# Seven-product feed-forward for a second group of rows, two products to a PSUM bank, its sums on GpSimd

### Which function is being tuned?

```python
def conv_ffn(h, hist, w_up, w_conv, b_conv, w_down):
    a, gate = jnp.split(h @ w_up, 2, axis=-1)          # 1024 -> 2 * 2816
    t = a.shape[1]
    ext = jnp.concatenate([hist.astype(a.dtype), a], axis=1)
    conv = b_conv
    for j in range(CONV_W):
        conv = conv + ext[:, j:j + t] * w_conv[j]
    return (jax.nn.silu(conv) * gate) @ w_down, ext[:, t:]

for l in range(DEPTH):
    ...                                                # mixers of layer l
    h, fc = conv_ffn(rmsnorm(xp, norm2[l]), hist0, ffn_up[l], ffn_conv_w[l], ffn_conv_b[l], ffn_down[l])
    xp = xp + h
```

### Which lines change?

Blocks 2 to 21 of F01 take the seven-product form. Products now go two to a bank and turn, in the order P1 P2, P6 P7, P5 P3, P4; this holds for F11 too. In F01 all sums of the products are on GpSimd (in F11 they stay on VectorE). Its scratch (the sums T2 to T4 and three products) is the half of `xT` of h = 0, which is stored in DRAM early in P10 and loaded again near the end of F01; these two transfers come from code that is in the kernel before and not used there (`put_aside`, `load_again`).

```diff
-SEVEN = {(1, 1): range(1, NF - 1)}
+SEVEN = {(0, 1): range(2, NF), (1, 1): range(1, NF - 1)}
...
+SEQ = (tuple((x,) for x in PRODUCTS), (PRODUCTS[0:2], PRODUCTS[2:4], PRODUCTS[4:6], PRODUCTS[6:7]))
...
-ON_POOL = ()
+ON_POOL = {(0, 1)}
...
-                for i in range(len(PRODUCTS)):
+                for i in range(len(SEQ[h])):
                     _turn("s", l, h, n, i, load=("u", l, h, n, 0))
...
-    return 3 if t.kind == "t" else 6.65 * wide if t.kind == "s" else ...
+    return 3 if t.kind == "t" else 6.65 * wide * len(SEQ[t.h][t.p]) if t.kind == "s" else ...
...
+            for name in [x.name for x in SEQ[t.h][t.p]]:          # add_products, on VectorE or GpSimd
+                if name in ("P6", "P7", "P3", "P4"):
+                    lane.wait_ge(s_ea, t.g0 + 1)
+                if name == "P6":
+                    eng.tensor_tensor(u2, u2, p1, ALU.add).then_inc(s_fix, 1)
+                    into_a(c0, p1, 0)
+                elif name == "P7":
+                    lane.wait_ge(s_fix, fixed + 1)
+                    eng.tensor_tensor(u3, u3, u2, ALU.add).then_inc(s_fix, 1)
+                elif name == "P3":
+                    into_a(c1, g, c1)
+                    lane.wait_ge(s_fix, fixed + 4)
+                    into_a(c1, u2, 0)
+                elif name == "P4":
+                    lane.wait_ge(s_fix, fixed + 4)
+                    eng.tensor_tensor(g0, g0, u3, ALU.add).then_inc(s_fix, 1)
+                    eng.tensor_tensor(g1, g1, u3, ALU.add).then_inc(s_fix, 1)
...
-            return k + (3 if t.kind == "s" else 2 if TURNS[k].kind == "s" and t.p < 3 else 1)
+            return k + ((2 if t.h else TANH) if t.kind == "s" else 2 if TURNS[k].kind == "s" and t.p < 3 else 1)
...
                     bank_free(pe, t.g0)
-                    ws, xs, cw = w_block(t, x.s), x_block(t.l, t.h, x.t), GRP[t.h][0][1]
-                    for i in range(4):
-                        mm = nc.tensor.matmul(PS[:, dbank(t.g0), 0:cw], ws[:, P * i:P * i + P], xs[:, i, :], start=(i == 0), stop=(i == 3))
+                    for y, x in enumerate(SEQ[t.h][t.p]):
+                        if x.s in S_ORDER:
+                            pe.wait_ge(s_ws, 4 * B + S_ORDER.index(x.s) + 1)
+                        if x.t in T_ORDER:
+                            pe.wait_ge(s_xs, 4 * list(SEVEN).index((t.l, t.h)) + T_ORDER.index(x.t) + 1)
+                        ws, xs = w_block(t, x.s), x_block(t.l, t.h, x.t)
+                        for i in range(4):
+                            mm = nc.tensor.matmul(PS[:, dbank(t.g0), y * cw:(y + 1) * cw], ws[:, P * i:P * i + P], xs[:, i, :], start=(i == 0), stop=(i == 3))
                     mm.then_inc(s_mm, 1)
...
+                    for y, x in enumerate(SEQ[t.h][t.p]):         # ScalarE: one copy out of the bank per product
+                        name, src = x.name, PS[:, dbank(t.g0), y * cw:(y + 1) * cw]
+                        if name in ("P1", "P6", "P7"):
+                            act.wait_ge(s_xs, 4 * list(SEVEN).index((t.l, t.h)) + 1)
+                            act.wait_ge(s_fix, max(0, len(U_ORDER) * (B - 1) + {"P1": 2, "P6": 5, "P7": 7}[name]))
...
-                    if name == "P2":
+                    if "P2" in names:
                         pool.wait_ge(s_mm, t.g0 + 1)
                         weight_sum(BLOCK_Q[t.q], "S4", "A12", "S2", ALU.subtract)
-                    elif name == "P7" and next_block is not None:
+                    elif "P7" in names and next_block is not None:
                         first_sums(next_block)
-                    elif name == "P3" and next_block is not None:
+                    elif "P3" in names and next_block is not None:
                         weight_sum(next_block, "S1", "A21", "A22", ALU.add)
```

More of the change, by code:

```diff
@@ L200, in group_of @@
 def group_of(block, name):
-    return TURNS[LAST[("s",) + BLOCKS[block] + ([x.name for x in PRODUCTS].index(name),)]].g0
+    l, h, n = BLOCKS[block]
+    return TURNS[LAST["s", l, h, n, [any(x.name == name for x in xs) for xs in SEQ[h]].index(True)]].g0
 TILE_DONE = [max(t.g0 + t.ng for t in TURNS if t.q == q) for q in range(len(TILES))]
@@ L358, in turn_time @@
         return 4 if t.p else 2
-    return 3 if t.kind == "t" else 6.65 * wide if t.kind == "s" else 13.3 * wide * (5.5 / 8 if t.kind == "dn" else 1)
+    return 3 if t.kind == "t" else 6.65 * wide * len(SEQ[t.h][t.p]) if t.kind == "s" else 13.3 * wide * (5.5 / 8 if t.kind == "dn" else 1)
 def step_times(kind, m):
@@ L615, in add_products @@
             p1, u2, u3 = (part_of(t, i) for i in range(3))
-            name = PRODUCTS[t.p].name
             def into_a(c, x, x0):
@@ L622, in into_a @@
                 ins.then_inc(s_fix, 1)
[L624 to L639, removed]
+            for name in [x.name for x in SEQ[t.h][t.p]]:
[15 more added lines that the diff above has]
+                    eng.tensor_tensor(g1, g1, u3, ALU.add).then_inc(s_fix, 1)
         def tanh_turn(t, l, h, n):
             k = UP_END[l, h, n]
-            return k + (3 if t.kind == "s" else 2 if TURNS[k].kind == "s" and t.p < 3 else 1)
+            return k + ((2 if t.h else TANH) if t.kind == "s" else 2 if TURNS[k].kind == "s" and t.p < 3 else 1)
         def product_turn(t, l, h, n):
@@ L904, in dense_tensor @@
                     weights_in(pe, t.q)
-                    x, B = PRODUCTS[t.p], BLOCKS.index((t.l, t.h, t.n))
+                    B, cw = BLOCKS.index((t.l, t.h, t.n)), GRP[t.h][0][1]
                     pe.wait_ge(s_xn, KD * (norm_of(k) + 1))
[L907 to L910, removed]
                     bank_free(pe, t.g0)
-                    ws, xs, cw = w_block(t, x.s), x_block(t.l, t.h, x.t), GRP[t.h][0][1]
-                    for i in range(4):
-                        mm = nc.tensor.matmul(PS[:, dbank(t.g0), 0:cw], ws[:, P * i:P * i + P], xs[:, i, :], start=(i == 0), stop=(i == 3))
+                    for y, x in enumerate(SEQ[t.h][t.p]):
[6 more added lines that the diff above has]
+                            mm = nc.tensor.matmul(PS[:, dbank(t.g0), y * cw:(y + 1) * cw], ws[:, P * i:P * i + P], xs[:, i, :], start=(i == 0), stop=(i == 3))
                     mm.then_inc(s_mm, 1)
@@ L1201, in dense_scalar @@
                     (c0, cw), (c1, _) = GRP[t.h]
[L1202 to L1216, removed]
+                    n = t.n % 2
@@ new lines, in dense_scalar @@
+                    for y, x in enumerate(SEQ[t.h][t.p]):
[3 more added lines that the diff above has]
+                            act.wait_ge(s_fix, max(0, len(U_ORDER) * (B - 1) + {"P1": 2, "P6": 5, "P7": 7}[name]))
+                        else:
+                            act.wait_ge(s_h, max(0, U - 1))
+                        act.wait_ge(s_mm, t.g0 + 1)
+                        if name in ("P2", "P3"):
+                            for c, w, gap in a_cols(t, c0 if name == "P2" else c1, cw):
+                                at = c - (c0 if name == "P2" else c1)
+                                ins = nc.scalar.activation(ab[:, n, gap + c:gap + c + w], src[:, at:at + w], ACT.Copy)
+                        else:
+                            dst = {"P1": part_of(t, 0), "P6": part_of(t, 1), "P7": part_of(t, 2), "P5": gb[:, n, c1:c1 + cw],
+                                   "P4": gb[:, n, c0:c0 + cw]}[name]
+                            ins = nc.scalar.activation(dst, src, ACT.Copy)
@@ L1217, in dense_scalar @@
                     ins.then_inc(s_ea, 1)
-                    if t.p == len(PRODUCTS) - 1:
+                    if t.p == len(SEQ[t.h]) - 1:
                         pending = (t.l, t.h, t.n, U)
@@ L1549, in dense_vector @@
                     add_products(dve, nc.vector, t)
-                if t.kind == "g" and t.j == 1 or t.kind == "s" and PRODUCTS[t.p].name == "P3":
+                if t.kind == "g" and t.j == 1 or t.kind == "s" and k == UP_END[t.l, t.h, t.n] - 1:
                     n, s = t.n, t.n % 2
@@ L1838, in pool_program @@
                 if t.kind == "s":
-                    name = PRODUCTS[t.p].name
+                    names = [x.name for x in SEQ[t.h][t.p]]
                     if (t.l, t.h) in ON_POOL:
                         add_products(pool, nc.gpsimd, t)
-                    if name == "P2":
+                    if "P2" in names:
                         pool.wait_ge(s_mm, t.g0 + 1)
                         weight_sum(BLOCK_Q[t.q], "S4", "A12", "S2", ALU.subtract)
-                    elif name == "P7" and next_block is not None:
+                    elif "P7" in names and next_block is not None:
                         first_sums(next_block)
-                    elif name == "P3" and next_block is not None:
+                    elif "P3" in names and next_block is not None:
                         weight_sum(next_block, "S1", "A21", "A22", ALU.add)
```

### Where does the old version spend its time?

One profiled execution on the slowest core, in us unless ns is written; L12 is line 12 of the kernel. 1 busy time (PEld: TensorE's weight loads), 2 busy tenths in 40 slices (PEclk: granted clock), 3 DMA queues, 4 the chain that ended last, 5 costly groups with the idle time before them and its releaser, 6 DMA issues. The chain is left out here.

```text
span 3929.5 us, 54494 instructions
## 1 busy us (share of the span) xinstructions
PE 3692.2 (94%) x21676; PEld 2935.9 (75%) x21676; DVE 2321.4 (59%) x4713; ACT 1128.6 (29%) x2672; POOL 758.1 (19%) x812
## 2 busy tenths in 40 slices
PE   7997899999999999999999998999989999899998
PEld 5765577787877667778767787887766777688887
DVE  1664566498963664549556554488955565554542
ACT  1124333211124442321234332111134443322221
POOL 2300220301101232220100015312000101453334
PEclk9998899999999999999999999999999999999999
DMA  4331223412212222342312123343221212342223
GB/s 146 97 113 58 83 90 95 137 52 78 84 51 75 69 88 84 105 124 81 96 63 73 60 66 116 114 115 110 73 80 40 77 38 67 87 145 86 65 82 96
DMA packets 151606, 339.55 MB, mean 86 GB/s; under 512 B 30184, under 2 KB 68648, under 8 KB 138040
## 3 DMA queue, kind: packets, MB, share of 16 engines
q1 hardware_dynamic: 91576, 291.04, 23.7%
q10 hardware_dynamic: 59776, 45.02, 3.9%
HBM read 299.33 MB, written 36.68 MB: 86 GB/s over the span
## 5 line engine op out<-in xcount | busy, mean ns | idle before, releaser
L901 PE MATMUL PS<-xn,wring 128*128 128x272 f32 (+1 forms) x7168 | 1682.0, 394 | 33.9 <-DVE xn L1527 11.7
L901 PEld LDWEIGHTS PS<-xn,wring 128*128 128x128 f32 x7168 | 1374.8, 194 | 298.4 <-issue 37.4
L1859 POOL TENSOR_TENSOR xT<-xT,res 128x272 f32<-128x272 f32 (+1 forms) x320 | 253.9, 795 | 2302.9 <-ACT res L1184 2254.8
L901 PE MATMUL PS<-dense,wring 128*128 128x256 f32 (+1 forms) x2816 | 662.7, 394 | 11.9 <-DVE dense L1509 6.3
L901 PEld LDWEIGHTS PS<-dense,wring 128*128 128x128 f32 x2816 | 537.6, 194 | 111.5 <-issue 10.9
L1604 DVE MAX8 top<-scr 128x8 f32<-128x384 f32 (+6 forms) x418 | 367.4, 879 | 12.2
L1605 DVE MATCH_REPLACE8 scr<-top,scr 128x384 f32<-128x384 f32 (+6 forms) x418 | 359.9, 861 | 0.0
L1184 ACT ACTIVATE res<-PS 128x272 f32<-128x272 f32 (+1 forms) x320 | 123.2, 387 | 587.0 <-PE PS L901 565.4
L922 PE MATMUL PS<-wring,xn 128*128 128x256 f32 (+1 forms) x1152 | 267.9, 392 | 4.0 <-ACT dense L1198 4.0
L922 PEld LDWEIGHTS PS<-wring,xn 128*128 128x128 f32 (+1 forms) x1152 | 213.1, 187 | 53.6 <-issue 8.8
L901 PE MATMUL PS<-catT,wring 128*128 128x272 f32 (+1 forms) x1024 | 231.5, 387 | 5.3 <-issue 2.7
(11 more groups left out here) (199 smaller groups left out, 4113.2 us busy)
## 6 DMA issues: line engine op xcount, KB each, us to landing
wring<-in_wu SPq DMA_DIRECT2D x88, 1024.0 KB, 4.9
wring<-in_wf SPq DMA_DIRECT2D x88, 512.0 KB, 3.7
wring<-in_wo SPq DMA_DIRECT2D x64, 512.0 KB, 3.7
wring<-in_wd SPq DMA_DIRECT2D x96, 320.0 KB, 2.9
wring<-in_wd SPq DMA_DIRECT2D x64, 384.0 KB, 3.1
wring<-in_wn SPq DMA_DIRECT2D x16, 1024.0 KB, 5.3
kv<-out_projT ACTq DMA_DIRECT2D x48, 256.0 KB, 4.1
out_projT<-dense SPq DMA_DIRECT2D x40, 272.0 KB
```

The source lines that it names most:

```text
L901: mm = nc.tensor.matmul(PS[:, dbank(t.g0), 0:cw], wtile(t.q, i), rhs, start=(kk == a), stop=(kk == b - 1))
L1859: nc.gpsimd.tensor_tensor(x, x, res[:, i % NRES, 0:cw], ALU.add).then_inc(s_res, 1)
```

### How fast was the old version?

| | us |
|---|---|
| median of three runs | 3944.47 |
| lowest, highest | 3930.16, 3952.78 |
| the profiled execution | 3931.35 |
| its span | 3929.5 |
| PE busy in it | 3692.2 (94%) |
| DVE busy | 2321.4 (59%) |
| ACT busy | 1128.6 (29%) |
| POOL (GpSimd) busy | 758.1 (19%) |

### What did the forecast say?

The prediction took TensorE to bound the kernel where the change acts; -34.4 + 8 + 10 + 4 = -12 us gave 3932 us, with a range of 3905 to 3966 us.

### What happened to the run time?

Run time went up by 1.5%.

| | before | after |
|---|---|---|
| median, us | 3944.47 | 4005.16 |
| lowest, highest | 3930.16, 3952.78 | 3999.36, 4013.65 |
| the profiled execution | 3931.35 | 3999.36 |
| its span | 3929.5 | 3997.5 |

The ratio is 1.0154, 95% interval 1.0129 to 1.0179: slower by about 61 us. That is outside the range of the prediction, and on the other side.

A forecast was written before the change was run, and what follows sets the result against it.

The forecast's parts named there:

- TensorE bounds F01, and 80 matmuls go: 34.4 us: In F01, TensorE 87 to 99% busy; four of 32 matmuls leave each of 20 blocks, 0.43 us each, saving 34.4 us.
- Pairing alone brings nothing: In F11, which keeps its matmuls, pairing products should gain nothing, as TensorE has no idle time there.
- VectorE is full in the top-k search, and six blocks' gain is lost there: 8 us: At 1800 to 1900 us VectorE is busy 94.8 of 100 us; most of six blocks' gain is lost, 8 us.
- GpSimd keeps up, as its 11.8 us of sums fit into 12.0 us of matmuls: Per F01 block, GpSimd's sums take at most 11.8 us against 12.0 us of matmuls, so it keeps up outside the search.
- The two engines slow each other and lengthen the mixers' chains: 10 us: VectorE and GpSimd slow each other; mixers' chains get longer while less dense work covers them, giving back 10 us.
- Loading the 2.2 MB again: 4 us: Reloading the 2.2 MB put aside stands ahead of small weight tiles of the last down projection, giving back 4 us.
- The sentence on the other side: GpSimd stretched to 15 us a block, ScalarE waits, TensorE held 3 us in 20 blocks, mixers slow: about 3975 us.

### Why was the prediction wrong?

The forecast was 12 us faster; the kernel became 61 us slower (3944 to 4005 us). Two steps of the sum failed. GpSimd was taken to keep up, so nothing was put down for standing and waiting on its sums: with the convolution issued two turns later the kernel took 3980 us, some 23 us better. And 10 us were put down for VectorE and GpSimd slowing each other: with GpSimd's sums cut to 8 columns the kernel took 3967 us, some 39 us better. These two are the main cause, and TensorE's clock, which had no term, made the gaps dearer.

**TensorE bounds F01, and 80 matmuls go: 34.4 us.** Right as far as it went. The trace lost 162 of 4256 TensorE records in F01, two for each of the 80 matmuls. But the gain did not show even in TensorE's busy time (660.9 to 658.9 us), because the granted clock fell from 0.97 to 0.92.

**Pairing alone brings nothing.** Right: F11, which was only paired, takes 489.8 us from its first matmul to the last in both traces. As windows of 450 us, the kernel before and then the kernel after:

```profile
3450.00:3900.00 450.00, 448.98 (x2079) 394.31 (x2078) 189.19 (x316) 97.09 (x243) 187.20 (x189) 1.00 0.29 93
```

```profile
3518.00:3968.00 450.00, 448.99 (x2079) 394.31 (x2078) 206.06 (x316) 90.99 (x243) 186.75 (x189) 1.00 0.30 93
```

**VectorE is full in the top-k search, and six blocks' gain is lost there: 8 us.** The direction was right, the size low. From the first convolution to that of block 7 the time went from 102.6 to 106.4 us where 10 us less had been on offer. With GpSimd's sums cut it was 102.0 us, so the search by itself is worth about the 8 us, and the rest came with GpSimd's sums. Before that stretch the activation sums T3, T2 and T4 (5.6 us on VectorE, ahead of a mixer step that ScalarE waits for) held F01 up by another 10 us: 77.1 to 87.3 us from F01's first matmul to its first convolution, and 87.3 in every kernel with seven-product blocks in F01. ScalarE stands for that step and only then empties the bank that TensorE needs:

```profile
1795.39 0.60 ACT L1298 ACTIVATE scr<-PS 128x512 f32<-128x512 f32 x1 [12.84 <-DVE scr L1601]
...
1797.26 5.05 PE L904 MATMUL PS<-xn,wring 128*128 128x256 f32 x12 [6.58 <-ACT dense L1243]
```

These three sums were in the change and had no term in the prediction.

**GpSimd keeps up, as its 11.8 us of sums fit into 12.0 us of matmuls.** This is the step that failed in kind. GpSimd kept up in throughput: its sums took about 11 us a block, and it was busy 315 of 754 us. What matters is when a given sum is ready and who stands for it meanwhile. The old convolution, at a block's last turn, used activations copied out two turns earlier and never waited. The new one stands at the turn P5 P3 and needs that turn's matmuls, ScalarE's copies and GpSimd's two additions, the latter often behind weight sums of the next block. The mixers' softmax steps stand behind it in VectorE's order, and TensorE waits for them: in one chain VectorE stood 5.79 us, and TensorE 5.01 us behind it. With the convolution issued two turns later (tanh and product one turn) and every sum kept, VectorE's wait for that sum fell from 28.9 to 0.5 us and the kernel from 4005 to 3980 us. The old kernel with such a wait added, and not one sum, lost some 11 us, although VectorE stood 46.8 us.

**The two engines slow each other and lengthen the mixers' chains: 10 us.** Right in mechanism, mis-sized: 23 to 39 us. With GpSimd's sums cut to 8 columns, same instructions and waits, so that most of each sum was left out, the kernel took 3967 us. VectorE stood as long at the convolution as with whole sums (30.5 against 28.9 us), so this gain is not a shorter wait there. ScalarE's waits for VectorE fell from 132 to 86 us (49 in the kernel before). The old kernel with plain blocks and eleven unused additions a block on GpSimd took 3967 us too, 23 us more than without them, VectorE's busy time in F01 rising by 43 us. The signs that I had read before (1.44 against 0.73 us for the gating product) were right, but I priced only the one operation and did not multiply over all of VectorE's 438 us there. The Trainium skill (page "SBUF — State Buffer", section "Who interferes with whom") states that VectorE and GpSimd share a port pair under an exclusive lock. It says that a VectorE operation with at most one SBUF input outside the two-port modes does not contend, that copies and `tensor_scalar` can enter those modes, and that there whoever issues first has the pair for the whole instruction. The trace agrees: MAX8, with one input, stayed at 560 ns (561 before), the two-column copy went from 161 to 756 ns, and the copy started at 2072.63, just behind a weight sum of GpSimd (2072.56), ended with it, at 2073.84 against 2073.83.

**Loading the 2.2 MB again: 4 us.** The size came out by luck. The transfer landed 8.5 us after its issue, and the stretch from the last convolution of F01 to its end grew from 58.1 to 62.5 us; the other kernels with seven-product blocks show 60.2 to 61.3. But no engine waited for a DMA in F01. What TensorE did wait for there is the last blocks' gating product, ahead of the down projection (0.7 us in the kernel before):

```profile
2411.66 5.06 PE L904 MATMUL PS<-dense,wring 128*128 128x256 f32 x12 [5.06 <-DVE dense L1514]
```

**What had no term at all: the clock.** A gap of 5 us at TensorE is not paid once. In F01 the granted clock fell from 0.97 to 0.92 of full speed, and matmuls behind a gap ran at the lower of the two levels (eight records took 2.02 us at a granted clock of 0.50 after 5.01 us idle, and eight of the same shape 1.11 us at 1.00 shortly before). That cost 32 us of slower matmuls on top of 62 us idle, nearly the whole gain of the change.

The main cause, then: GpSimd's sums slow VectorE and lengthen the mixers' chains (39 us when they are cut, 23 us when unused ones are added to the old kernel), and a convolution that must wait for the current turn stands in front of the mixers in VectorE's order (23 us). Each opens gaps at TensorE that its clock makes dearer. With both taken away the kernel took 3944 us, ratio 1.0013 to the kernel before. What of the 39 us is neither contention nor a shorter wait at the convolution was not separated.

Even then the 34 us do not show: F01 is 687 us long, 7 less than before. TensorE's gaps ahead of mixer matmuls are then back at 26.0 us (27.3 in the kernel before, 63.1 in the kernel after). Those ahead of dense matmuls are not: 28.0 us against 5.6. Of these, 17.4 us end when ScalarE has copied a bank out (2.6 before), 6.6 of them in the one gap ahead of the first convolution, and 6.0 us with a gating product at the start of the down projection. Slower matmuls cost 6 us more. What makes ScalarE late for the other gaps was not followed up.

P11 and F10 behind F01 are also longer by 3 and 6 us in the kernel after. The old kernels with plain blocks, whose code there is the same, show up to 1 us more in P11 and 6 and 12 us more in F10, and their F01 starts 12 us later, so the 6 us are within what two traces differ by; the 3 us stay unexplained. F01's length in one trace is no surer than that.

The sentence on the other side (GpSimd stretched, ScalarE waits for its sums before emptying the banks, 3975 us) named the right direction with the wrong queue. ScalarE never stood for GpSimd in F01 but 132 us for VectorE, and GpSimd's residual additions were not stretched (793 ns, 798 before). TensorE was held by product banks not yet emptied, but for 15.3 us in four gaps and not 3 us in each of 20 blocks.

### What carries over to other kernels?

Where several chains are woven into one program order per engine, ask of every moved operation what its wait holds up behind it, and let it use results at least one turn old (23 us here); a sum of busy times against the time at hand doesn't answer that. Price work moved to GpSimd by what it does to all of VectorE's two-input, copy and `tensor_scalar` work beside it; unused operations on GpSimd in the old kernel measure that before anything is rebuilt. And a kernel that keeps TensorE full has its clock to lose: here 62 us of new gaps cost 32 us more in slower matmuls.

### What was unexpected of the hardware?

- A copy of two columns took up to 1227 ns in F01 (median 1154, against 163 before), the length of the GpSimd operation beside it: a small VectorE operation can pay for the whole length of GpSimd's.
- GpSimd's additions were slowed much less in return: those of 512 columns took 1379 to 1413 ns on average in F01, where the shortest took 1256.
- 4094 records took TensorE as much busy time (658.9 us) as 4256 (660.9 us), as the granted clock was 0.92 in place of 0.97.
